# Two encoder layers on one core: weight slots of the output projection freed one by one, gate rows begun after three half gathers, one turn moved behind scores

## The chip, the cores and the metric

One NeuronCore of a Trainium2 chip runs the whole program. The metric is device time in microseconds (us) of one execution; lower is better. TensorE's two clock levels are 1.2 and 2.4 GHz; the profile gives the granted clock as a share of the higher one.

## What is computed

A trunk of two layers over 256 tokens of width 1024, all in float32. Cut to what matters:

```python
for layer in range(2):
    h = rmsnorm(x, mix_norm[layer])
    x = x + (mixer_ab(h) if layer % 2 == 0 else mixer_c(h))   # attention, then output projection
    h = rmsnorm(x, ffn_norm[layer])
    x = x + hier_moe(h)     # one group of 4, then 2 of its 8 experts, SwiGLU, weighted sum
# mixer_ab: 8 heads of dilated windows merged, 8 heads in a band of +-128 with a sink; query/key norm, ALiBi
# mixer_c : 16 query heads on 4 key/value heads, query/key norm, rotary positions, dense softmax
```

The weights of all 32 experts of both layers are read, 1 MB for each of gate, up and down: 192 MB of the 233.6 MB that the program moves.

## The kernel before, in words

**Weights.** Every weight block is a *unit* of 1 MB (128 partitions of 2048 floats), numbered in the order of use: in layer 0, 9 units of input projection (0 to 8), 4 of output projection (9 to 12), 96 of experts (13 to 108); in layer 1, 6, 4 and 96 more (109 to 114, 115 to 118, 119 to 214). SyncE's queue (SP) loads them strictly in this order, one DMA per unit, and a load waits until the last tenant of its slot is done. There are 19 ring slots, and 6 more that serve as slots while attention doesn't need their memory: four in `shared`, one in `xT`, one in `heads`. `place_units()` (line 139) hands out the slots at build time: each unit takes the slot with the lowest rank, and ranks stand for the order in which slots come free. Slots of the attention buffers are ranked "norms", "pairs", "input", "attention", then those of the output projection, then "attended" and "stream". `WHERE[n]` holds a unit's slot and whose place it takes; `load()` (line 624) turns this into a wait: for `s_att` (attended heads) where it was "attention", for `s_logit_ps` where it was "stream", for `s_used` (units used, counted in order) where it was a unit.

In both layers seven loads fill the time around the end of attention. In layer 0 they are units 31 ("attention"), 32 to 35 (the slots of the four output units), 36 ("attended") and 37 ("stream"). After them come the four *parted* units 38 to 41: they take the slots of the first batch's gate weights, and `load_part` (line 653) loads them in three parts, a quarter of all four (256 KB each) once gate rows 0 and 1 have been used (`s_part`), a second quarter after gate rows 2 and 3, and the remaining half of each (512 KB) when all gate rows are done.

**Attention.** Heads go in pairs. For each pair: `scores` (line 816) on TensorE (PE), `maxima` on VectorE (DVE), exponentials on ScalarE (ACT), `normalise` on DVE, `turn_prob` (line 835, transposes) on PE, copied by ACT, `prob_values` (line 851) on PE, copied to the attended heads by ACT (`s_att`). The output projection is `project(layer, cp, k)` (line 862), in the text *row (cp, k)*: head pair k into quarter cp of the output, 4 matmul instructions on the page (a float32 matmul counts as two). Its first row in a quarter waits for `residual` of that quarter, an ACT copy of the stream into PSUM (`s_res`). Output unit k // 2 holds the weights of rows k and k+1, so a unit is done after row (3, odd k). `turn(1, 5)` transposes the last slab of query heads, which DVE has rotated (`rotate`, line 1463) and ACT copies out (`take_heads`, line 1197).

**Order.** `ORDER_0` and `ORDER_1` are lists written by hand. PE, ACT and DVE each walk the same list and do their share of every entry. `LAST_ROWS` closes both: residual 3, rows (3,0) to (3,2), turn_prob 7, rows (3,3) to (3,5), prob_values 7, row (3,6); `router` (line 890) then issues rows (0,7), (1,7), (2,7), four token transposes, row (3,7), the other transposes and the router's logits.

**Experts.** Eight batches of four experts. A batch gathers its 128 slots of tokens by matmul with a one-hot matrix, multiplies by gate and up weights in rows of 128 input features (`rows_of`, 8 rows each), by the down weights, and scatters. In the first batch of a layer the gather is cut in four pairs of chunks, `gather_two(q)` (line 1036, 8 instructions: two chunks for each of two token tiles), each taken out of PSUM by DVE at line 1652 before the gate rows that need it: pairs 0 and 1, gate rows 0 and 1, pair 2, rows 2 and 3, pair 3, rows 4 to 7.

Of the kernel before, what the change touches and what calls it, by code (L numbers as in the profile page):

```python
# [16 lines left out]
NT = SEQ // P  # L17
# [3 lines left out]
PAIRS = HEADS // 2  # L21
# [117 lines left out]
def place_units():  # L139

    free = {s: (-1, None) for s in range(LOW)}
    loads = [-1] + [0] * ATTENDED
    where = []
    for layer in range(2):
        outs, experts = first_unit(layer, "out"), first_unit(layer, "experts")
        until = (("stream", "attention", "pairs", "norms"), ("stream", "norms", "attention", "norms"))[layer]
        order = {"norms": outs - 0.9, "pairs": outs - 0.8, "attention": outs - 0.5, "stream": experts - 0.4}  # L150
        high = {LOW + i: (order[what], what) for i, what in enumerate(until)}
        high[ATTENDED] = (experts - 0.45, "attended")
        high[INPUT] = (outs - 0.7, "input")
        for n in range(first_unit(layer, "in"), experts + PER_ROUND):
            may = dict(free)
            if experts <= n < experts + PER_ROUND - LOW:
                may.update(high)
            s = min(may, key=lambda k: (may[k][0], k))
            loads[s] += len(PART_ENDS) if may[s][1] in PARTED else 1
            where.append((s, loads[s], may[s][1]))  # L160
            seen = experts - 0.5 if outs <= n < experts else n
            (high if s >= LOW else free)[s] = (seen, n)
    return where

# [4 lines left out]
def hybrid_moe_kernel(nc, xT_d, small_d, bias_d, rope_d, ab_in, ab_out, c_in, c_out, gate_d, up_d, down_d, out_d):  # L169
    with ExitStack() as ctx:  # L170
# [347 lines left out]
        def each(what, *indices):  # L518
            return [(what, i, 0) for i in indices]
# [31 lines left out]
            + each("turn_prob", 2) + each("scores", 3) + each("turn", 4) + rows((0, 1), (1, 0))  # L551
            + each("prob_values", 2) + each("normalise", 3) + rows((1, 1)) + each("norm", 4)
            + each("turn_prob", 3) + each("scores", 4) + rows((0, 2)) + each("prob_values", 3)
            + each("normalise", 4) + each("rotate", 5) + rows((1, 2), (0, 3))
            + each("turn_prob", 4) + each("turn", 5) + each("residual", 2) + each("scores", 5) + each("prob_values", 4)
            + each("normalise", 5) + rows((1, 3), (2, 0))
            + each("turn_prob", 5) + each("scores", 6) + rows((2, 1), (0, 4)) + each("prob_values", 5)
            + each("normalise", 6) + rows((2, 2), (2, 3))
            + each("turn_prob", 6) + each("scores", 7) + rows((1, 4), (2, 4), (0, 5)) + each("prob_values", 6)
# [181 lines left out]
        def _(pe):  # L741
# [120 lines left out]
            def project(layer, cp, k):  # L862
# [6 lines left out]
                for c in (2 * cp, 2 * cp + 1):  # L869
                    ins = pe.matmul(bank2(Y[cp], 2)[:, c % 2, :], w[:, k % 2, c * P:(c + 1) * P], attT[:, k, :],  # L870
                                    start=False, stop=(k == PAIRS - 1 and c % 2 == 1), skip_group_check=True)
                if k == PAIRS - 1:
                    ins.then_inc(*((s_used, OUTS) if cp == 3 else (s_proj, 1)))

            def warm_up(b, src, count):

# [140 lines left out]
            def batch(rd, step, place):  # L1017
# [15 lines left out]
                    if t == NT - 1:  # L1033
                        ins.then_inc(sig.gather_ps, 1)

                def gather_two(q):
                    for t in range(NT):
                        if q == 0:
                            pe.wait_ge(sig.onehot, NT * g + t + 1)
                        b, half = FIRST_BANK[q]  # L1040
                        for c in range(2):
                            at = (2 * q + c) * P
                            ins = pe.matmul(bank2(b, 4)[:, 2 * half + c, :], tokens[:, t, at:at + P], onehot[:, t, :],  # L1043
                                            start=(t == 0 and c == 0), stop=(t == NT - 1), skip_group_check=True)
                    ins.then_inc(s_first_ps, 1)

                def rows_of(stage, c):
                    for j in range(BATCH):
# [6 lines left out]
                first = sig is main and place == 0  # L1055
                if first:
                    gather_two(0)
                    gather_two(1)
                else:
                    for half, t in ((0, 0), (0, 1), (1, 0), (1, 1)):  # L1060
                        gather(half, t)
# [4 lines left out]
                for c in range(NC):  # L1066
# [4 lines left out]
                    ins = rows_of(0, c)  # L1071
                    if first and (c + 1) * DFF in PART_ENDS[:-1]:
                        ins.then_inc(s_part, 1)
                    if first and c in (1, 3):
                        gather_two(2 + c // 2)
                ins.then_inc(sig.used, STAGE)
                if first:
                    pe.sem_inc(sig.gather_ps, 2)
# [729 lines left out]
```

## Time and profile before

| | |
|---|---|
| median of three runs | 644.33 us (642.72 to 644.75) |
| the profiled execution | 643.38 us, of which the span on the core is 641.4 us |
| PE, DVE, ACT busy | 89%, 34%, 22% of the span |
| bytes moved | 233.6 MB, mean 364 GB/s |
| mean granted TensorE clock | 0.961 |

The span runs from the first to the last instruction; 2.0 us lie around it. PE's 89% is a share of busy time and says nothing of which engine sets the end. Pages and views cut the span in slices: GB/s in a slice of about 420 is the most that is seen anywhere in this program.

### The profile page before, as it was taken

To read this page: it belongs to the slowest core of one execution; us is meant where nothing else is said; L and a number is where in the kernel's file an instruction comes from. 1 tells how busy PE (TensorE), PEld (TensorE's weight loads), DVE (VectorE), ACT (ScalarE), POOL (GpSimd) and SP (SyncE) were. 2 spreads that over 40 slices of the span, in tenths; PEclk is the share of its full clock that TensorE was granted. 3 is DMA by queue.
4 is the path that set the end of the run, shared out by engine and by line. 5 is a ranking of instruction groups with operands and counts; after the bars stand their busy time and mean duration, and the time that the engine had idled before them with its cause. 6 is when DMAs were issued, how large, how long until landed. Compare 5 with 4: busy or idle time off the path is not lost.

```text
span 641.4 us, 12030 instructions
## 1 busy us (share of the span) xinstructions
PE 572.3 (89%) x4984; PEld 410.6 (64%) x4984; DVE 215.8 (34%) x723; ACT 139.4 (22%) x359; POOL 6.1 (1%) x25
## 2 busy tenths in 40 slices
PE   8999999999999698667989999999999969866896
PEld 7888776785566365353758876788556636535373
DVE  4234446162232122020326686406223212202041
ACT  2143445231101000000131365613110100000011
POOL 0100000000000000000010000000000000000000
PEclk9999999999999989798999999999999998979699
DMA  8999936299999999999999992419999999999994
GB/s 329 423 417 417 416 141 209 91 371 378 419 419 420 419 419 420 421 420 421 421 415 421 420 421 116 195 43 368 382 420 419 420 420 418 420 422 420 419 422 192
DMA packets 37934, 233.60 MB, mean 364 GB/s; under 512 B 4208, under 2 KB 4336, under 8 KB 11760
## 3 DMA queue, kind: packets, MB, share of 16 engines
q1 hardware_dynamic: 34992, 227.49, 86.6%
q10 hardware_dynamic: 2880, 5.24, 2.3%
q8 instruction: 44, 0.72, 0.5%
q14 instruction: 18, 0.15, 0.1%
HBM read 231.67 MB, written 1.05 MB: 363 GB/s over the span
## 4 chain that ended last, share of the span: by engine, by line
PE 68%; DMA 20%; DVE 4%; issue 3%; ACT 2%; SPq 2%; DVEq 0%; ACTq 0%
DMA ring<-in_moe_w_down 13%; PE banks L1050 13%; PE banks L784 13%; PE banks L870 7%; PE banks L1030 6%; PE banks L1103 6%; PE banks L1113 6%; DMA ring<-in_moe_w_up 5%; PE banks L830 2%; PE banks L759 2%; SPq L651 2%; PE banks L847 2%; PE banks L858 2%; DMA desk<-in_bias 1%; PE banks L1043 1%
## 5 line engine op out<-in xcount | busy, mean ns | idle before, releaser
L1050 PE MATMUL banks<-ring,desk 128*32 128x256 f32 x1408 | 110.4, 398 | 20.1 <-DMA ring<-in_moe_w_up 10.9
L784 PE MATMUL banks<-ring,hT 128*128 128x256 f32 x416 | 94.6, 382 | 0.0
L1050 PEld LDWEIGHTS banks<-ring,desk 128*32 128x32 f32 x1408 | 57.2, 115 | 55.4 <-issue 30.3
L784 PEld LDWEIGHTS banks<-ring,hT 128*128 128x128 f32 x416 | 77.3, 190 | 13.2 <-issue 3.6
L1030 PE MATMUL banks<-desk,hT 128*128 128x128 f32 x448 | 56.8, 289 | 10.0 <-issue 10.0
L1103 PE MATMUL banks<-ring,desk 128*32 128x512 f32 x416 | 55.3, 640 | 10.9 <-DMA ring<-in_moe_w_down 6.2
L1030 PEld LDWEIGHTS banks<-desk,hT 128*128 128x128 f32 x448 | 56.4, 205 | 11.3 <-issue 10.7
L870 PE MATMUL banks<-heads,ring 128*128 128x256 f32 x256 | 61.9, 387 | 1.2 <-ACT heads L1242 1.2
L1050 PE MATMUL banks<-shared,desk 128*32 128x256 f32 x352 | 55.4, 413 | 0.0
L870 PEld LDWEIGHTS banks<-heads,ring 128*128 128x128 f32 x256 | 46.4, 190 | 13.8 <-issue 6.6
L1113 PEld LDWEIGHTS banks<-desk 128*128 128x128 f32 x224 | 41.4, 190 | 17.1 <-issue 12.0
L1113 PE MATMUL banks<-desk 128*128 128x256 f32 x224 | 52.1, 386 | 0.0
L1315 ACT ACTIVATE desk<-banks 128x256 f32<-128x256 f32 x16 | 6.1, 383 | 183.1 <-PE banks L1050 183.0
L1660 DVE TENSOR_TENSOR desk<-banks,small 128x512 f32<-128x512 f32 x28 | 19.4, 692 | 76.8 <-PE banks L1030 76.8
L1103 PEld LDWEIGHTS banks<-ring,desk 128*32 128x32 f32 x416 | 14.0, 116 | 38.4 <-issue 31.2
L1701 DVE TENSOR_TENSOR desk<-banks,desk 128x256 f32<-128x256 f32 x14 | 5.9, 425 | 93.8 <-PE banks L1050 93.8
L1703 DVE COPY desk<-banks 128x512 f32<-128x512 f32 x14 | 9.7, 692 | 82.4 <-PE banks L1103 82.4
L1050 PEld LDWEIGHTS banks<-shared,desk 128*32 128x32 f32 x352 | 26.6, 119 | 8.1
L1050 PE MATMUL banks<-xT,desk 128*32 128x256 f32 x96 | 26.6, 440 | 0.0
L1516 DVE CUSTOM_DVE_ANT_0 shared<-banks,desk 128x256 f32<-128x256 f32 x32 | 12.8, 423 | 37.2 <-PE banks L830 25.8
L1320 ACT ACTIVATE desk<-banks 128x256 f32<-128x256 f32 x14 | 5.4, 383 | 85.9 <-PE banks L1094 85.9
L830 PE MATMUL banks<-shared,heads 64*128 64x256 f32 x128 | 18.1, 402 | 0.0
(191 smaller groups left out, 640.1 us busy)
## 6 DMA issues: line engine op xcount, KB each, us to landing
ring<-in_moe_w_down SPq DMA_DIRECT2D x58, 1024.0 KB, 27.0
ring<-in_moe_w_gate SPq DMA_DIRECT2D x46, 1024.0 KB, 27.0
ring<-in_moe_w_up SPq DMA_DIRECT2D x42, 1024.0 KB, 26.9
shared<-in_moe_w_up SPq DMA_DIRECT2D x14, 1024.0 KB, 20.7
ring<-in_ab_w_in SPq DMA_DIRECT2D x8, 1024.0 KB, 18.5
shared<-in_moe_w_gate SPq DMA_DIRECT2D x8, 1024.0 KB, 18.1
xT<-in_moe_w_up SPq DMA_DIRECT2D x6, 1024.0 KB, 22.7
ring<-in_c_w_in SPq DMA_DIRECT2D x6, 1024.0 KB, 23.8
```

Of the source, the lines that this page charges most:

```text
L651: sp.dma_start(ring_of(n), src).then_inc(s_unit[s], 16)
L759: ins = pe.matmul(bank2(SLAB_BANK[layer][0], NT)[:, t, :], hT[:, c, t * P:(t + 1) * P], slab_weights(layer, 0)[:, c, :], start=(c == 0 and ...
L784: ins = pe.matmul(bank2(SLAB_BANK[layer][s], NT)[:, t, :], hT[:, c, t * P:(t + 1) * P], w[:, c, :], start=(c == 0 and t == 0), stop=(c == ...
L830: ins = pe.matmul(bank2(r, NT)[:, t, :], heads[rows, i, t * P:(t + 1) * P], keysT[rows, kt, :], start=(t == 0), stop=True, skip_group_chec ...
L847: ins = pe.transpose(bank2(2 + r, NT)[:, c, t * P:(t + 1) * P], prob[:, r, t, c * P:(c + 1) * P], ident)
L858: ins = pe.matmul(bank(4)[r * HD:(r + 1) * HD, 0:SEQ], values[layer][:, c, cols[r]:cols[r] + HD], probT_of(layer, i)[:, r, c, :], start=(c ...
L870: ins = pe.matmul(bank2(Y[cp], 2)[:, c % 2, :], w[:, k % 2, c * P:(c + 1) * P], attT[:, k, :], start=False, stop=(k == PAIRS - 1 and c % 2 ...
L1030: ins = pe.matmul(bank(2 + half)[:, c * P:(c + 1) * P], tokens[:, t, half * HALF + c * P:half * HALF + (c + 1) * P], onehot[:, t, :], star ...
L1050: ins = pe.matmul(bank((4, 0)[stage])[j * SLOTS:(j + 1) * SLOTS, 0:DFF], gathered[:, c, j * SLOTS:(j + 1) * SLOTS], w[:, c, :], start=(c = ...
L1103: ins = pe.matmul(bank(2 + half)[j * SLOTS:(j + 1) * SLOTS, :], hiddenT[:, k, j * SLOTS:(j + 1) * SLOTS], w[:, k, half * HALF:(half + 1) * ...
L1113: ins = pe.matmul(bank2(Y[c // 2], 2)[:, c % 2, :], outputs[:, c * P:(c + 1) * P], scatter, start=False, stop=(c % 2 == 1), skip_group_che ...
L1660: V.tensor_tensor(gathered[:, 4 * h:4 * h + 4, :], bank2(2 + h, 4), gains[:, 2 * rd.layer + 1, 4 * h:4 * h + 4].unsqueeze(2) .to_broadcast ...
```

## The change

Three edits. First, each unit of the output projection is reported as used after its last row in quarter 3, where before all four were reported after row (3,7); the planner ranks the first three of these slots ahead of "attention". In layer 0, units 31, 32 and 33 then take the slots of output units 0 to 2, unit 34 the "attention" memory, unit 35 the slot of the last output unit; in layer 1 units 137 to 141 go the same way. All other units keep their slots. Second, in each layer's first batch the second pair of chunks is gathered for token tile 0 only before gate rows 0 and 1, and for tile 1 after them. Third, in layer 1 row (0,3) and turn 5 stand behind scores 5, with residual 2 behind them.

```diff
@@ place_units @@
-            seen = experts - 0.5 if outs <= n < experts else n
+            seen = n
+            if outs <= n < experts:
+                seen = experts - 0.5 if n == experts - 1 else outs - 0.6 + 0.01 * (n - outs)
@@ ORDER_1 @@
-            + each("normalise", 4) + each("rotate", 5) + rows((1, 2), (0, 3))
-            + each("turn_prob", 4) + each("turn", 5) + each("residual", 2) + each("scores", 5) + each("prob_values", 4)
-            + each("normalise", 5) + rows((1, 3), (2, 0))
+            + each("normalise", 4) + each("rotate", 5) + rows((1, 2))
+            + each("turn_prob", 4) + each("scores", 5) + rows((0, 3)) + each("turn", 5) + each("residual", 2)
+            + each("prob_values", 4) + each("normalise", 5) + rows((1, 3), (2, 0))
@@ project @@
-                if k == PAIRS - 1:
-                    ins.then_inc(*((s_used, OUTS) if cp == 3 else (s_proj, 1)))
+                if cp == 3:
+                    if k % 2:
+                        ins.then_inc(s_used, 1)
+                elif k == PAIRS - 1:
+                    ins.then_inc(s_proj, 1)
@@ gather_two @@
-                def gather_two(q):
-                    for t in range(NT):
+                def gather_two(q, *tiles):
+                    for t in tiles or range(NT):
...
-                    ins.then_inc(s_first_ps, 1)
+                    if t == NT - 1:
+                        ins.then_inc(s_first_ps, 1)
@@ batch @@
                     gather_two(0)
-                    gather_two(1)
+                    gather_two(1, 0)
...
-                    if first and c in (1, 3):
-                        gather_two(2 + c // 2)
+                    if first and c == 1:
+                        gather_two(1, 1)
+                        gather_two(2)
+                    elif first and c == 3:
+                        gather_two(3)
```

## Rows read from the trace of the kernel before

**Rows 1.** The page, part 2: bytes moved in 40 equal slices of the span.
```profile
GB/s 329 423 417 417 416 141 209 91 371 378 419 419 420 419 419 420 421 420 421 421 415 421 420 421 116 195 43 368 382 420 419 420 420 418 420 422 420 419 422 192
```
**Rows 2.** Chain that ended last, in time: start us, us, what.
```profile
297.79 27.96 DMA ring<-in_moe_w_down
...
545.47 57.34 DMA ring<-in_moe_w_down x2
602.95 6.49 PE banks L1103 x32
```
**Rows 3.** Windows: from:to, us, busy by engine, clock, DMA share, GB/s.
```profile
602.00:608.00 6.00, 5.05 (x24) 1.36 (x28) 0.00 (x0) 0.60 (x1) 0.00 (x0) 0.50 1.01 422
```
**Rows 4.** SP's queue, layer 0: start us, us of issuing, what, count.
```profile
125.25 0.33 SPq L651 DMA_DIRECT2D shared<-in_moe_w_up  x1
129.78 0.33 SPq L651 DMA_DIRECT2D ring<-in_moe_w_up  x1
...
134.65 0.33 SPq L651 DMA_DIRECT2D shared<-in_moe_w_gate  x1
143.70 1.28 SPq L660 DMA_DIRECT2D ring<-in_moe_w_gate  x3
...
148.74 1.71 SPq L660 DMA_DIRECT2D ring<-in_moe_w_gate  x3
```
**Rows 5.** Windows of the same stretch of layer 0.
```profile
115.00:126.00 11.00, 11.00 (x59) 9.08 (x58) 0.01 (x1) 1.47 (x4) 0.00 (x0) 1.00 0.00 1
126.00:130.00 4.00, 4.00 (x24) 3.52 (x23) 1.39 (x2) 0.81 (x2) 0.00 (x0) 1.00 0.74 262
130.00:132.00 2.00, 2.00 (x21) 1.95 (x19) 1.92 (x4) 2.00 (x7) 0.00 (x0) 1.00 0.55 119
132.00:146.00 14.00, 13.09 (x125) 11.32 (x125) 9.02 (x48) 2.96 (x8) 0.00 (x0) 1.00 1.01 426
146.00:150.00 4.00, 4.00 (x68) 2.60 (x70) 2.04 (x7) 0.92 (x1) 0.00 (x0) 1.00 0.95 324
```
**Rows 6.** Chain in layer 0, around the last rows and the first gather.
```profile
114.08 6.24 PE banks L870 x28
...
121.19 2.59 PE banks L870 x12
...
140.54 2.10 PE banks L1043 x16
```
**Rows 7.** Timeline, DVE: taking the first gathered pair (idle before, releaser).
```profile
141.78 0.42 DVE L1652 TENSOR_TENSOR desk<-banks,small 128x256 f32<-128x256 f32 x1 [0.54 <-PE banks L1043]
```
**Rows 8.** SP's queue, layer 1: the same two issues.
```profile
434.42 0.33 SPq L651 DMA_DIRECT2D ring<-in_moe_w_up  x1
...
448.33 1.28 SPq L660 DMA_DIRECT2D ring<-in_moe_w_gate  x3
```
**Rows 9.** Timeline of layer 1's attention: start us, us, engine, line, what, idle before.
```profile
396.77 0.62 DVE L1535 TENSOR_SCALAR shared<-shared,rowinv 128x256 f32<-128x256 f32 x2
396.86 1.13 PE L870 MATMUL banks<-heads,ring 128*128 128x256 f32 x4 [0.37 <-ACT heads L1242]
...
397.83 1.04 PE L847 MATMUL banks<-small,shared 128*128 128x128 f32 x8
...
399.64 1.16 PE L809 MATMUL banks<-small,desk 128*128 128x128 f32 x8 [0.77 <-DVE desk L1491]
...
401.47 0.60 ACT L1257 ACTIVATE banks<-xT 128x512 f32<-128x512 f32 x1
...
401.80 1.08 PE L858 MATMUL banks<-shared 128*64 128x256 f32 x8
...
401.96 1.29 DVE L1508 TENSOR_REDUCE negmax<-banks 128x2 f32<-128x512 f32 x2 [2.38 <-PE banks L830]
...
404.50 0.40 ACT L1242 ACTIVATE heads<-banks 128x256 f32<-128x256 f32 x1
...
406.11 1.14 PE L830 MATMUL banks<-shared,heads 64*128 64x256 f32 x8
```

## The prediction

> **What bounds the kernel now.** First the page's slices of bytes moved [rows 1]. Out of 40 slices most stand at 415 to 423 GB/s; the weak ones are the first, the sixth to tenth, the 25th to 29th and the last. So transfers run flat out from about 145 us on, until layer 1's attention has filled every slot, stop there, and run flat out again to the end. Then the chain that ended last [rows 2]: each layer's experts end behind a long DMA piece (27.96 us, and 57.34 us for two), after which only PE work is left. From 602.95 us to the end the chain is PE's own, started by a landing. The third view, SP's queue beside the windows around the end of attention [rows 4, 5], shows where the stream restarts. Late in a layer PE waits for units, which come at 12 of 1.049 MB for a batch of experts, 30.0 us at 420 GB/s. Hence the rule for this kernel: a microsecond is saved if the moment from which the transfers never pause again comes earlier with the same bytes behind it; or if PE's work ahead of that moment shortens.
>
> **Edit 1, slots given up row by row.** Layer 0. Before, unit 31 is issued at 125.25, when the last head pair is attended, and units 32 to 36 from 129.78 on, after row (3,7); unit 37 at 134.65 [rows 4]. In the windows [rows 5] nothing moves from 115 to 126, and 126 to 130 moves 4 x 262 = 1048 KB, one unit. At 420 GB/s a unit takes 2.50 us; it is over by about 129.3, so its full rate began as if at 126.8, 1.55 us after the issue. For the second burst: 238 KB by 132.0 is 0.57 us, a start at 131.43, 1.65 us after 129.78. I take 1.6 us from issue to full rate.
>
> When are the slots free after the change? The 28 instructions from 114.08 are seven rows at 0.89 us [rows 6], four of ORDER_0 and (3,0) to (3,2). Row (3,1) ends 6 x 0.89 later, at 119.4. The twelve from 121.19 are (3,3) to (3,5): they end at 122.1 and 123.8. So units 31, 32, 33 are issued at 119.5, 122.1, 123.8. Each moves in 2.5 us: full rate from 121.1, and the third is over by 128.7. Unit 34 (issued 125.3, attention) follows to 131.2, units 35 and 36 (129.8) to 136.4, unit 37 (134.65) to 138.9. Three transfers have moved 10 to 12 us ahead.
>
> But the eighth transfer is the first quarter of the parted units, and that waits for gate rows 0 and 1: issued at 143.70 [rows 4]. Nothing in this edit moves it. Before, the backlog hid this wait: units 32 to 37 are 6.291 MB; 0.238 moved by 132 and 14 x 426 = 5.964 MB by 146 [rows 5], so they end at 146.2. A quarter issued at 143.70 would flow from 145.3. After the change DMA idles from 138.9 and restarts at 145.3: **0.9 us gained, not the 7.5 us of three units.** The idle time only moves from before the burst to behind it.
>
> **Edit 2, gate rows earlier.** Sixteen gather instructions take 2.10 us [rows 6], a half pair (4) 0.525. The first pair ends at 141.6, and DVE has taken it from 141.78 to 142.20 [rows 7]. Before, PE covers that with the whole second pair, to 142.64. After, the half pair ends at 142.12 and PE waits for DVE until about 142.3. Rows 0 and 1, and with them the first quarter's issue, come 0.35 us earlier, at 143.35. The 4 instructions and their weights only move; the 0.15 us that PE waits reaches gate rows 2 to 7, and SP's second and third parts (issue 148.74, full rate 150.5). Two quarters of four units at the 324 GB/s of 146 to 150 [rows 5] take 6.5 us, 144.9 to 151.4, so these issues stay covered; cover gone, they would cost their own 0.15 us. DVE's router weights fall between pairs 1 and 2 and have 1 us of room. Together edits 1 and 2 move the unbroken stream from 146.2 to 144.95: **-1.25 us in layer 0**. Bounds: if the small first quarter takes 1 us longer than a whole unit to reach full rate, +0.25 remains; if it flowed at once on issue, 2.85.
>
> Layer 1 repeats the pattern: its two issues lie 13.91 us apart, against 13.92 in layer 0 [rows 8, 4]. So again **-1.25**.
>
> Here a page bears on the 1.6 us. The windows show a unit issued at 125.25 moving, in 126 to 130, all its bytes [rows 5]; the first are there inside a microsecond, the full rate is not. By that, the trace agrees with the Trainium skill, "DMA: Bandwidth & Descriptors", section "Latency and other measured facts", which puts the first byte of a DMA of this queue about 0.6 us behind the issue. Were 0.6 us also the whole delay of the quarter, the sum would be 1.0 us better in each layer, -2.25 instead of -1.25.
>
> **Edit 3, turn 5 behind scores and a row.** Layer 1, before [rows 9]: PE waits 0.37 us for row (0,3), runs turn_prob 4 in one go (397.83), then waits 0.77 us for DVE's rotation, turns from 399.64, and only then does scores 5 (8 instructions, done at 401.8) and prob_values 4 (from 401.80), which ends at 402.8; each of these three groups of 8 takes 0.9 to 1.1 us. DVE stood idle 2.38 us for those scores. After: row (1,2) is over by 396.5; turn_prob 4 does its first half at once and its second when DVE has normalised the second head (396.77 + 0.62 = 397.4), so it ends at 397.9. Scores 5 to 399.0 (1.06), row (0,3) to 399.85 (its attended pair is long there), turn 5 to 400.75 with the rotation ready at 399.6, prob_values 4 to 401.75. That is 1.05 us earlier.
>
> What is late next? DVE reaches the maxima of pair 5 at 399.65 (it rotates until then), 2.3 us earlier than 401.96. ACT's four exponentials ended 2.54 us behind that start (404.50 is the next instruction); now at 402.2. Behind them on ACT: take_heads 5 (0.6) and residual 2 (0.6, line 1257), ready at 403.4, where it was at 402.1. Row (2,0) waits for it: (1,3) is done at 402.65, (2,0) runs 403.45 to 404.35, turn_prob 5 to 405.2, scores 6 from 405.2. Before, scores 6 began at 406.11. So 0.15 of the 1.05 is given back: **-0.9 us**. Unit 136, queued behind residual 2's second copy, is issued 1.2 us later, ahead of a pause of the transfers (the 27th slice moves 43 GB/s [rows 1]), which covers it; with that cover gone it would be the start of the stream and cost its 1.2 us. PE then runs to the restart without a pause in this stretch, so the restart comes 0.9 us earlier. Bounds: 0 (ACT one microsecond later still) and -1.3 (no wait at row (2,0), and turn_prob 5's second half ready too).
>
> **The sum.** -1.25 - 0.9 - 1.25 = -3.4 us. Rounded for small losses -3.3: span 641.4 to 638.1, this execution's 643.38 to 640.1. The median of the runs shown lies 0.95 above the profiled one, so the forecast is 644.33 - 3.3 = **641.0 us**. About 0.3% (1.9 us) is what a measurement of this kernel can tell from no change.
>
> **Rivals.**
> *A, the slots' whole gain.* Three units ahead by 7.5 us in each layer: 644.3 - 15 - 0.9 = 628.4. For it: the diff frees three slots 6 to 10 us earlier. Against it: the eighth transfer's wait. 0.03.
> *B, a quicker restart.* If the quarter flows 0.6 us after its issue, 2.25 in each layer: -5.4, 638.9. For it: four small transfers enter idle engines. Against: the slow first windows of both bursts. 0.09.
> *C, the cold restart eats edit 1.* 0.25 in each layer and 0.9: -1.4, 642.9. For it: the quarters moved at 324 GB/s even behind a full backlog [rows 5]; with none, the first may be slower. 0.15.
> *D, edit 3 gives nothing* (ACT's residual copy holds row (2,0) a microsecond longer): -2.5, 641.8. 0.13.
> *E, slower: the clock.* From 602.95 the 32 instructions of line 1103 take 6.49 us, at the granted clock 0.50 (1.2 GHz), after PE had waited for data [rows 2, 3]; at twice the clock they would take 3.2. Everything behind them to the end is on PE. If the shift of transfers against PE leaves the low level on for two more stretches of work like this one, 6.5 us are added, less 3.3: +3.2, 647.5. It turns slower than before from 3.3 us on, one such stretch. Against it: transfers and PE shift together once PE waits on data, so the pattern should be carried along. A page speaks for its being possible: the Trainium skill, "TensorE: Matmul & The Clock Gate", "What's actually happening", says throttled is the default state and activity releases it; the trace agrees, 0.50 behind a wait [rows 3]. 0.07, of which most is a real loss.
> *Forecast* -2.5 to -4.3: 0.53.
>
> **How the numbers follow.** Range: from B's 638.9, with its own scatter 638.4, to C's 642.9 with the scatter of medians, 643.6; outside lie A and E and tails, under 2 in 10. The likeliest case alone is 640.0 to 641.9. Faster by over 0.3% (under 642.4): forecast, A, B, most of D: 0.70. Same: C, part of D, mild E: 0.22. Slower: 0.08.
>
> **What the profile after would show.** Ring loads issued near 119.5, 122.1, 123.8 and bytes in the windows from 121; a pause of some 6 us about 139 to 145 where there was none; the first quarter's issue near 143.35, and the same three signs in layer 1; scores 5 of layer 1 before turn 5, scores 6 about 0.9 us earlier relative to the layer's start; layer 0's last landing about 1.25 us earlier. Wrong would be: no pause behind unit 37 (A), first bytes of the quarter late (C), a low granted clock in the last 30 us (E), or PE waiting over a microsecond at row (2,0) (D).

## The result, and the profile after

| | before | after |
|---|---|---|
| median of 20 executions, us | 644.24 | 642.75 |
| profiled execution's span, us | 641.4 | 640.7 |
| mean granted TensorE clock | 0.961 | 0.965 |

The ratio is 0.998 with a 95% interval of 0.9974 to 0.9987, which is 0.8 to 1.7 us less; the medians differ by 1.5 us. One execution of the kernel before, in the slow state, took 739.15 us; it is counted in the median, and the ratio is of fast runs alone. The forecast was 641.0 us, 3.3 us less. The time lies in the forecast's range and the direction is right, but the gain is less than half of what was said.

First the page of the changed kernel, part 2: bytes moved in 40 slices, to set against [rows 1].
```profile
GB/s 329 421 417 420 415 143 208 225 291 327 421 419 420 418 419 421 420 420 422 419 416 420 420 419 122 198 173 287 341 421 419 421 418 420 420 422 420 421 420 188
```
Slices 8 to 10 stood at 91, 371, 378 and are now 225, 291, 327; 27 to 29 stood at 43, 368, 382 and are now 173, 287, 341. What came earlier in the eighth was mostly taken from the next two.

SP's queue in layer 0 of the changed kernel (start us, us of issuing, what, count), to set against [rows 4].
```profile
119.93 2.93 SPq L653 DMA_DIRECT2D ring<-in_moe_w_up  x2
124.26 0.33 SPq L653 DMA_DIRECT2D ring<-in_moe_w_down  x1
125.70 0.33 SPq L653 DMA_DIRECT2D shared<-in_moe_w_down  x1
...
135.09 0.33 SPq L653 DMA_DIRECT2D shared<-in_moe_w_gate  x1
143.91 1.28 SPq L662 DMA_DIRECT2D ring<-in_moe_w_gate  x3
...
146.46 1.28 SPq L662 DMA_DIRECT2D ring<-in_moe_w_gate  x3
...
149.41 1.34 SPq L662 DMA_DIRECT2D ring<-in_moe_w_gate  x3
```
In this profile everything up to 115 us is already 0.45 us later than in the one of before: the last rows' first 28 instructions begin at 114.53 instead of 114.08 [rows 6]. So layer 0 is read from the issue of unit 37, 135.09 here and 134.65 before. With that offset the three early units are where they were forecast (119.5, 122.1 and 123.8 plus 0.45: the group of two begins at 119.93, its second ends at 122.86, the third is issued at 124.26). The first quarter is issued 8.82 us behind unit 37, where it was 9.05: 0.23 us gained, where 0.35 was forecast. The second quarter is issued at 146.46, and was at 145.79; less the offset it is 0.22 us later.

Windows of the changed kernel (columns as in [rows 3]): what was moved when.
```profile
115.00:126.00 11.00, 11.00 (x59) 9.08 (x58) 0.46 (x2) 1.92 (x4) 0.00 (x0) 1.00 0.47 168
...
140.00:144.00 4.00, 3.44 (x35) 2.58 (x34) 1.96 (x8) 0.00 (x0) 0.00 (x0) 1.00 0.09 37
...
145.00:155.00 10.00, 8.98 (x136) 5.25 (x138) 3.59 (x14) 2.32 (x4) 0.00 (x0) 1.00 0.94 301
...
162.00:325.00 163.00, 137.75 (x1492) 89.35 (x1491) 36.22 (x98) 13.13 (x32) 0.00 (x0) 0.94 1.01 420
...
444.00:448.00 4.00, 3.44 (x35) 2.58 (x34) 1.86 (x8) 0.00 (x0) 0.00 (x0) 1.00 0.20 80
449.00:459.00 10.00, 8.98 (x135) 5.21 (x137) 3.52 (x13) 2.33 (x4) 0.00 (x0) 1.00 0.93 306
```
The same stretches of the kernel before, which behind a restart carried more.
```profile
145.00:155.00 10.00, 8.98 (x136) 4.97 (x132) 2.73 (x9) 2.32 (x4) 0.00 (x0) 1.00 0.99 347
...
162.00:325.00 163.00, 135.94 (x1494) 88.02 (x1497) 36.63 (x99) 13.11 (x32) 0.00 (x0) 0.94 1.01 420
...
449.00:459.00 10.00, 8.98 (x136) 5.25 (x138) 2.90 (x9) 2.32 (x4) 0.00 (x0) 1.00 0.99 354
```
Three things are to be seen. From 115 to 126 us 1.85 MB move where nothing did. From 140 to 144 the queue runs dry (nothing at all moves from 142 to 144, and 0.03 MB by 145; the pause was forecast from 139). And from 145 to 155, when the parted units come, 301 GB/s flow where 347 did: 0.46 MB less in ten microseconds. From 162 on both kernels move 420.

How large is the lead then? One window of 43 us is laid in each kernel around the same piece of work, from 17 us ahead of unit 37's issue (unit 142's in layer 1) to 26 us behind it. The two of before:
```profile
117.65:160.65 43.00, 41.06 (x362) 31.43 (x361) 16.58 (x66) 10.16 (x22) 0.00 (x0) 1.00 0.77 296
422.28:465.28 43.00, 41.06 (x362) 31.44 (x361) 16.58 (x66) 10.16 (x22) 0.00 (x0) 1.00 0.77 298
```
and of after:
```profile
118.09:161.09 43.00, 40.91 (x361) 31.32 (x360) 16.58 (x66) 10.17 (x22) 0.00 (x0) 1.00 0.81 302
421.99:464.99 43.00, 40.91 (x361) 31.31 (x360) 16.58 (x66) 10.17 (x22) 0.00 (x0) 1.00 0.81 303
```
6 GB/s by 43 us are 0.26 MB, 5 are 0.22 MB. At 420 GB/s these are **0.61 and 0.51 us of lead**, where 1.25 and 1.25 had been forecast. Windows laid in the same way in other kernels of the experiments below say how far single profiles can be trusted. With edit 1 (the change again, edits 1 and 2, edit 1 alone) the leads are 0.92, 0.61 and 0.82 us in layer 0 and 0.10, 0.31 and 0.41 in layer 1, so one lead is good to some 0.4 us. The rate behind the restart, in the ten microseconds that begin 10 us behind unit 37's issue (unit 142's in layer 1), separates better: 302 to 318 GB/s in layer 0 and 286 to 306 in layer 1 in the four profiles with edit 1, 338 to 347 and 320 to 354 in three without it (before, edit 3 alone, short units).

Did layer 0's lead reach the end of the layer, as forecast? The chain of the kernel before has its last transfer of layer 0 in [rows 2], over at 325.75. After it layer 1's first product of the input projection begins here:
```profile
332.44 7.15 PE banks L759 x32
```
The same two places of the changed kernel:
```profile
298.28 28.01 DMA ring<-in_moe_w_down
...
332.99 7.14 PE banks L761 x32
```
The landing is at 326.29, 0.54 us later, and layer 1 begins 0.55 us later. Less the offset of 0.44 us at unit 37, that is 0.1 us later, and not 1.25 earlier. In a repeat of the change it is 0.35 us earlier. The sign that was forecast isn't there; what the lead of layer 0 is worth at the layer's end is within the scatter of single profiles.

Gather and gate rows in the chain of the changed kernel (start us, us, what), to set against [rows 6].
```profile
140.98 1.22 PE banks L1048 x8
...
142.22 0.44 DVE desk L1661
...
142.79 1.07 PE banks L1056 x16
143.86 1.53 PE banks L1048 x12
145.39 1.00 PE banks L1056 x16
146.39 1.09 PE banks L1048 x8
147.48 5.36 PE banks L1056 x96
```
The chain now goes over DVE, as forecast: PE waits for the first pair to be taken out, and rows 0 and 1 start 1.81 us behind the gather, before 2.10. The half pair that was put off stands behind them (12 instructions instead of 8), and all later gate rows are later by it.

Edit 3, timeline of the changed kernel in layer 1 (start us, us, engine, line, what, idle before), to set against [rows 9].
```profile
398.58 1.14 PE L832 MATMUL banks<-shared,heads 64*128 64x256 f32 x8
...
400.06 1.28 DVE L1517 TENSOR_REDUCE negmax<-banks 128x2 f32<-128x512 f32 x2
...
400.62 1.05 PE L811 MATMUL banks<-small,desk 128*128 128x128 f32 x8
...
403.89 0.73 PEld L872 LDWEIGHTS banks<-heads,ring 128*128 128x128 f32 x4 [0.55 <-ACT banks L1266]
...
405.82 1.13 PE L832 MATMUL banks<-shared,heads 64*128 64x256 f32 x8
```
Scores 6 begin at 405.82 and began at 406.11; this profile is 0.55 us late where layer 1 starts (332.99 against 332.44), so edit 3 gained 0.84 us. The wait of row (2,0) for residual 2 is there, 0.55 us.

### The profile page after: what moved, and what is told of

Its sections match the earlier page's. It is cut to its first block, busy times and chain, and to the rows that moved or that the text cites. A ratio compares the mean times of both kernels' runs of the same rounds, so it can differ in the third digit from the quotient of the medians.

```text
span 640.7 us, 12030 instructions
## 1 busy us (share of the span) xinstructions
PE 574.4 (90%) x4984; PEld 413.5 (65%) x4984; DVE 215.7 (34%) x723; ACT 139.6 (22%) x359; POOL 6.2 (1%) x25
## 3 DMA queue, kind: packets, MB, share of 16 engines
HBM read 231.67 MB, written 1.05 MB: 363 GB/s over the span
## 4 chain that ended last, share of the span: by engine, by line
PE 62%; DMA 24%; SPq 4%; DVE 4%; issue 3%; ACT 2%; DVEq 0%; ACTq 0%
PE banks L786 13%; PE banks L1056 12%; DMA ring<-in_moe_w_up 9%; DMA ring<-in_moe_w_down 9%; PE banks L872 8%; PE banks L1112 5%; PE banks L1035 5%; PE banks L1122 5%; SPq L653 4%; DMA xT<-in_moe_w_up 4%; PE banks L761 2%; PE banks L832 2%; PE banks L849 2%; PE banks L860 2%; DMA desk<-in_bias 1%
## 5 line engine op out<-in xcount | busy, mean ns | idle before, releaser
L1056 PE MATMUL banks<-ring,desk 128*32 128x256 f32 x1472 | 115.1, 394 | 15.2 <-DMA ring<-in_moe_w_up 8.5
L1056 PEld LDWEIGHTS banks<-ring,desk 128*32 128x32 f32 x1472 | 60.8, 113 | 48.3 <-issue 22.9
L1112 PE MATMUL banks<-ring,desk 128*32 128x512 f32 x384 | 57.7, 663 | 18.6 <-DMA ring<-in_moe_w_down 7.0
L1056 PE MATMUL banks<-shared,desk 128*32 128x256 f32 x288 | 53.8, 407 | 0.0
L1112 PEld LDWEIGHTS banks<-ring,desk 128*32 128x32 f32 x384 | 15.5, 119 | 51.3 <-issue 44.2
L1056 PEld LDWEIGHTS banks<-shared,desk 128*32 128x32 f32 x288 | 25.3, 117 | 8.1
L1112 PE MATMUL banks<-shared,desk 128*32 128x512 f32 x48 | 25.1, 673 | 0.0
L1056 PE MATMUL banks<-xT,desk 128*32 128x256 f32 x96 | 25.0, 420 | 0.0
```

The lines of the kernel that those rows point to most:

```text
L1056: ins = pe.matmul(bank((4, 0)[stage])[j * SLOTS:(j + 1) * SLOTS, 0:DFF], gathered[:, c, j * SLOTS:(j + 1) * SLOTS], w[:, c, :], start=(c = ...
L1112: ins = pe.matmul(bank(2 + half)[j * SLOTS:(j + 1) * SLOTS, :], hiddenT[:, k, j * SLOTS:(j + 1) * SLOTS], w[:, k, half * HALF:(half + 1) * ...
```

## The experiments

All medians are of 5 to 12 executions; three kernels were executed once, which is said there. The times of the kernel before were taken on the same chip in the same batch.

| run | median, us | before, us | ratio, 95% interval |
|---|---|---|---|
| edit 3 alone | 643.40 | 644.14 | 0.9984 (0.9972 to 0.9996) |
| edits 1 and 2 | 643.38 | 644.14 | 0.9990 (0.9978 to 1.0002) |
| edit 1 alone | 643.79 | 644.14 | 0.9991 (0.9979 to 1.0002) |
| short units | 641.49 | 644.14 | 0.9953 (0.9937 to 0.9969) |
| halves on the change | 646.54 | 643.99 | 1.0036 (1.0017 to 1.0054) |
| halves on before | 646.35 | 643.99 | 1.0033 (1.0019 to 1.0047) |
| eighths on the change | 644.82 | 643.99 | 1.0005 (0.9994 to 1.0016) |
| parts laid out in one piece | 641.82 | 643.92 | 0.9965 (0.9952 to 0.9978) |
| gate rows read elsewhere | 643.13 | 644.09 | 0.9987 (0.9974 to 1.0001) |
| two queues, on the change | 638.97 | 643.98 | 0.9920 (0.9902 to 0.9937) |
| two queues and parts in one piece, on the change | 639.55 | 643.98 | 0.9921 (0.9905 to 0.9938) |
| two queues, on the change, again | 638.75 | 643.82 | 0.9929 (0.9917 to 0.9942) |
| two queues, on before | 643.01 | 643.82 | 0.9989 (0.9980 to 0.9998) |
| the change again | 642.73 | 643.98 | 0.9978 (0.9966 to 0.9989) |

### Which edit, and does a lead reach the end?

Edit 3 alone is the ORDER_1 part of the diff. Edits 1 and 2 are the rest of it.

> The kernel before with the new order of layer 1 alone (row (0,3), turn 5 and residual 2 behind scores 5). Both theories give the same: the traces of before and after put this edit at 0.84 us by the start of scores 6, and the stream of transfers restarts by that much earlier, so -0.8 to -0.9 us, 643.4 for a median of 644.2. If it gives -1.5 us, all of the change's gain is this edit and the other two give nothing at all.

> The change without its new order: slots given up one by one and the gate rows after three half gathers. 'Full start' (the prediction): -2.5 us, 641.7. 'Thin restart' (small pieces into an empty queue flow at under 300 GB/s and give back what the earlier start won): -0.6 us in all, at most -1, 643.4 or more. The trace should again show a pause in the transfers of some 4 to 6 us behind unit 37 and some 290 GB/s in the first 8 us after it.

Measured: -0.74 for edit 3, -0.76 for edits 1 and 2 where the forecast had said -2.5. The interval of edits 1 and 2 reaches from -1.4 to +0.1 us, so it does not exclude that they change nothing, but it excludes -2.5. The missing time is in the transfers' part. Edit 1 without edit 2 (`gather_two(1)` whole again):

> Edit 1 alone, gate rows as before. 'Full start': -0.9 us in each layer, -1.8, 642.4. 'Thin restart': the first quarter is issued where it was before, but into an empty queue: 0 to -0.3 us, or even a loss of a few tenths, 644.0 to 644.5.

It gave -0.35, with an interval that does not exclude no change at all, but excludes the -1.8 of 'full start'. Its leads in the windows (0.82 and 0.41 us) are no smaller than those of edits 1 and 2 together (0.61 and 0.31), so what edit 2 adds isn't shown by any run. Then the bound itself: the kernel before, one unit per layer loaded by half, so that 0.52 MB (1.25 us at 420 GB/s) are missing in each layer and nothing else moves.

```diff
+                if n in SHORT:   # unit 30 of each layer's experts
+                    sp.dma_start(ring_of(n)[:, 0:D], src[:, 0:D]).then_inc(s_unit[s], 16)
+                    return
```


> The kernel before, in each layer one unit of the second batch (an up weight) is loaded only by its first half, so 0.524 MB less per layer behind the restart; the numbers of one expert are changed by it. It takes 1.25 us off the stream of each layer (524 KB at 420 GB/s), as much as the prediction gave edits 1 and 2. If the stream sets the end everywhere, as both 'full start' and 'thin restart' have it, the time falls by 2.5 us, 641.7. If a lead in the stream is lost on the way to the layer's end ('lost later'), it falls by under 1 us.

-2.65 (-4.1 to -2.0): a lead of 1.25 us in each layer does reach the end. So the stream sets the end, and the change did not make the lead that it was said to make.

### Why the parted units come slowly

On the change and on the kernel before, two parts instead of three (`PART_ENDS = (UNIT // 2, UNIT)`), then four on the change, the first two an eighth each:

> The changed kernel, the four parted units loaded in two parts of 512 KB (after gate rows 0 to 3, and after all) instead of 256, 256 and 512 KB. The stream restarts 2.5 us later in each layer. 'Full start' holds that this costs 2.5 us a layer less the gap it had: +4 us or more, 647. 'Thin restart' holds that the first quarter brings next to nothing because it moves at under 300 GB/s: +0 to +1.5 us, 643 to 644.3.

> The kernel before with the same two parts of 512 KB. Its backlog lasts to 146.2 and the first half would flow from 147.5. 'Full start': 1.3 us of pause in each layer, +2.6, 646.8. 'Thin restart': the pause is paid back by 4.2 MB at 420 instead of 360 GB/s (10.0 against 11.6 us): -0.6 to +0.5, 643.6 to 644.7.

> The changed kernel, the first quarter of the parted units cut in two: 128 KB of each after gate row 0, 128 KB after row 1, then 256 and 512 KB. The stream restarts 0.5 us earlier, with four more DMAs of 0.43 us of SP's time each and rows of 1 KB. 'Full start': -1.0 us, 641.7. 'Thin restart': still smaller pieces, 0 to +1.5 us.

Halves cost 3.8 us over the change and 2.4 over before. Both times, 646.54 and 646.35, lie near what 'full start' gave (647 and 646.8) and far from 'thin restart', which had held that the first quarter brings next to nothing: it brings a good deal, though it moves slowly. The windows of the first show that the halves' restart is later (one microsecond after another, from 146: 16, 33, 221, 274, 229 GB/s), and that a piece of twice the size does not make it fast. Eighths restart at 144 instead of 145 and end some 2 us behind the change. The windows of the ten microseconds, halves on the change, then eighths on the change:
```profile
145.00:155.00 10.00, 8.98 (x136) 5.55 (x138) 4.02 (x15) 2.20 (x4) 0.00 (x0) 1.00 0.67 200
```
```profile
145.00:155.00 10.00, 8.98 (x134) 5.11 (x136) 3.39 (x12) 2.33 (x4) 0.00 (x0) 1.00 0.78 226
```
Here the earlier first piece was worth nothing, as what follows it moves no faster.

Small pieces in the middle of a full stream: on the kernel before, units 42 to 49 in quarters, 148 to 155 in halves, each still in its turn.

```diff
+                if n in PIECES:
+                    w = UNIT // PIECES[n]
+                    for k in range(PIECES[n]):
+                        sp.dma_start(ring_of(n)[:, k * w:(k + 1) * w], src[:, k * w:(k + 1) * w])\
+                            .then_inc(s_unit[s], 16)
+                    return
```


> The kernel before; eight whole units right behind the parted ones are loaded in pieces: in layer 0 (units 42 to 49) each as four DMAs of 256 KB with rows of 2 KB per partition, in layer 1 (units 148 to 155) each as two of 512 KB with rows of 4 KB. It measures pieces by themselves, in a stretch where the queue is long. 'Thin pieces' (the pieces themselves are slow): 290 to 350 GB/s over the 8.4 MB of layer 0, 20 us instead of 20.0 at 420 becomes 24 to 29, and something between for layer 1. 'Empty queue' (pieces are slow only where nothing is queued behind them): about 420 GB/s in both.

A single execution, 646.51. The window in it, where before moves 419 with whole units:
```profile
165.00:175.00 10.00, 8.98 (x144) 4.79 (x148) 2.65 (x8) 1.04 (x3) 0.00 (x0) 1.00 1.05 386
```
386 with quarters; 408 with halves, from 470 to 480 in layer 1, where before has 419. Size costs something under a full queue, but not enough for 301. The same pieces issued column by column over four units, as the parted ones are:

> The kernel before with the same 32 quarters (layer 0) and 16 halves (layer 1) of eight whole units as in the run of small pieces, but issued as the parted units are: the same columns of four units one after the other, then the next columns. Under a full queue, away from any pause. 'Same columns' (rows of 2 or 4 KB that all engines read at one place of an 8 KB pitch are slow in HBM when several pieces in a row do so): 280 to 330 GB/s over that stretch instead of about 400. 'Empty queue': about 400 again, since the queue is full.

A single execution, 647.08, and the same 386: the order of the columns is no cause. Then quarters into an idle queue, with no other transfer under way: units 29 to 31 in quarters, in layer 1 134 to 136 in halves and 137 in quarters, with the same edit.

> The kernel before; the units that are loaded into an idle queue during attention come in pieces: in layer 0 units 29, 30 and 31 as four quarters of 256 KB each, in layer 1 units 134 to 136 as two halves each and 137 as four quarters. PE is busy with attention then and reads none of these slots. Control: unit 31 of the kernel before, one whole unit into an idle queue, moves 82, 238, 418 and 311 KB in its four microseconds. 'Empty queue' (small pieces with nothing behind them are slow by themselves): quarters at some 300 GB/s, a unit over 5 us or more, halves between. 'Slots being read' (the pieces are slow only where they are written into slots that PE is reading, or while PE runs gate rows): 385 to 420 GB/s, as whole units. Time of the kernel: no change, 643.5 to 645.

A single execution, 645.78. Its windows around two of the lonely units, then those of before with whole units:
```profile
104.00:105.00 1.00, 1.00 (x6) 0.87 (x6) 0.85 (x5) 0.00 (x0) 0.00 (x0) 1.00 0.84 277
105.00:106.00 1.00, 1.00 (x8) 0.57 (x8) 0.87 (x4) 0.97 (x4) 0.00 (x0) 1.00 1.05 332
106.00:107.00 1.00, 1.00 (x10) 0.52 (x7) 0.75 (x4) 1.00 (x6) 0.00 (x0) 1.00 0.92 285
...
112.00:113.00 1.00, 1.00 (x6) 0.88 (x5) 0.83 (x5) 1.00 (x5) 0.00 (x0) 1.00 0.83 229
```
```profile
105.00:106.00 1.00, 1.00 (x8) 0.48 (x8) 0.71 (x5) 1.00 (x6) 0.00 (x0) 1.00 1.00 426
106.00:107.00 1.00, 1.00 (x7) 0.60 (x4) 0.91 (x4) 1.00 (x5) 0.00 (x0) 1.00 0.99 418
...
112.00:113.00 1.00, 1.00 (x6) 0.59 (x6) 0.71 (x4) 1.00 (x6) 0.00 (x0) 1.00 0.95 401
```
A whole unit reaches 401 to 467 GB/s in its full microseconds (the 467 in layer 1), its quarters 229 to 332. This is about the restart's rate, away from the restart. By the bytes, a unit in quarters is over some 4.7 to 5.2 us behind its first issue, a whole one 4.1 to 4.2. Layer 1's six halves in a row lose less: they made 377 GB/s over 7 us, where the whole units made 407.

### What it is not

Are the slots slow to fill because gate rows 2 to 7 still read them? On the change, these rows of the first batch read the up weights instead.

```diff
+                        other = sig is main and place == 0 and stage == 0 and c >= 2
+                        w = rd.weights(place, 1 if other else stage, j).rearrange("p (c n) -> p c n", c=NC)
...
+                if first:
+                    rd.arrived(pe, step, place, 1)
```


> The changed kernel, but in each layer's first batch the gate rows 2 to 7 read the up weights (other slots, long landed) instead of the gate weights, so the numbers of four experts change; PE's instructions, waits and the loads are the same, only the slots into which the parted pieces are written are no longer read at the time. 'Slots being read': the 10 us behind the restart go from about 300 to 385 GB/s or more, -1.5 us a layer, 640 or less. 'Empty queue': still about 300, 642.7.

643.13, and 283 GB/s from 145 to 155: no. (The second part of the edit makes PE wait for the up weights, which had landed long before.) Is it the layout, since a quarter of a unit's columns is 2 KB in each of 128 rows of 8 KB? On the change, the parted units are laid out in memory with each part in one piece.

```diff
-                sp.dma_start(ring_of(n)[:, cols], src[:, cols]).then_inc(s_unit[s], 16)
+                lo, hi = cols.start * P, cols.stop * P
+                piece = src.rearrange("p n -> (p n)")[lo:hi].rearrange("(p n) -> p n", p=P)
+                sp.dma_start(ring_of(n)[:, cols], piece).then_inc(s_unit[s], 16)
```


> The changed kernel; the parted units lie in HBM with their three parts one behind the other, each contiguous (a permutation when the arrays are laid out), so that a piece is read as one run of 256 or 512 KB instead of 128 rows at a pitch of 8 KB. Nothing else differs. 'Rows at a pitch' (the pieces are slow because of how they lie in HBM): the 10 us at about 300 GB/s become 7.5 at 400, -1 to -2.5 us per layer at most, 640.5 to 641.8 for a changed kernel of 642.75. 'Empty queue' or slots that PE is reading at the time: no difference, 642.7.

641.82, 0.9 us under the change, and the two ratios' intervals just overlap; the restart in layer 0 stays at 304 GB/s, that of layer 1 moves 336 where the change has 306 and its repeat 286. The layout isn't the main cause, though a small part of it can't be ruled out.

### What it is: one queue with little ahead of it

The parted units are shared between two queues: j = 0 and 1 are issued by SP, j = 2 and 3 by ACT, which has little else to do there. Bytes, pieces, slots and waits are the same.

```diff
-                                for j in range(STAGE):
-                                    load_part(n + j, expert_unit(k + j), part)
+                                for j in (0, 1):
+                                    load_part(sp, n + j, expert_unit(k + j), part)
@@ act, ahead of its first wait of the layer's first batch @@
+                if sig is main and place == 0:
+                    for part in range(len(PART_ENDS)):
+                        for j in (2, 3):
+                            load_part(act, *parted_unit(rd.layer, j), part)
```


> The changed kernel; of the four parted units two are loaded by SP's queue as before and two by ACT's queue (six DMAs of each layer move there), same pieces, same waits. 'Too little in flight': with two queues each engine has two pieces to work at, and the 10 us behind the restart flow at 350 to 420 GB/s instead of 300; -1 us a layer, 641 for a changed kernel of 642.75. 'Each small piece is slow, whatever stands beside it': 300 as before, 642.7.

> The same two queues, and the three parts of each parted unit contiguous in HBM as in the run of contiguous parts (641.8). If both help and add up: 640.5 to 641.5; if only the layout counts: 641.8.

638.97, with the other layout on top 639.55: 3.8 us under the change in the same batch, 5.0 under before. The windows of it, whose 17 us ahead of unit 37 begin at 118.08:
```profile
118.08:161.08 43.00, 40.91 (x361) 31.32 (x360) 16.56 (x66) 10.17 (x22) 0.00 (x0) 1.00 0.81 316
...
145.00:155.00 10.00, 8.98 (x136) 5.25 (x138) 3.57 (x14) 2.33 (x4) 0.00 (x0) 1.00 1.00 367
...
420.24:463.24 43.00, 40.92 (x361) 31.32 (x360) 16.56 (x66) 10.16 (x22) 0.00 (x0) 1.00 0.82 307
```
367 GB/s where one queue made 301; the lead over before in layer 0 is 20 by 43 us, 0.86 MB or 2.0 us. The two queues issue their first quarters together, at 143.90 and 144.30, where SP alone issued the fourth at 145.23. Is the earlier issue all of it? In single microseconds, the change:
```profile
146.00:147.00 1.00, 1.00 (x14) 0.68 (x7) 0.28 (x1) 0.00 (x0) 0.00 (x0) 1.00 0.94 279
147.00:148.00 1.00, 1.00 (x17) 0.71 (x19) 0.43 (x1) 0.00 (x0) 0.00 (x0) 1.00 0.86 270
```
and with two queues:
```profile
146.00:147.00 1.00, 1.00 (x14) 0.69 (x7) 0.27 (x1) 0.00 (x0) 0.00 (x0) 1.00 1.01 365
147.00:148.00 1.00, 1.00 (x17) 0.70 (x19) 0.42 (x1) 0.00 (x0) 0.00 (x0) 1.00 1.00 375
```
The first four quarters, 1.05 MB, are issued by 145.7 in both. With one queue only 0.31 MB of them had moved by 146 and 0.86 MB by 148, so issued bytes were waiting all that time, and they flowed at 279 and 270 GB/s. So it is not the issuing alone. In a repeat, the ten microseconds that begin 10 us behind unit 37's issue move 372 GB/s (this run 368, the change 302 and its repeat 318).

Is this just a better kernel, whatever the change? The same edit on the kernel before, beside a second run of it on the change:

> The kernel before, with none of the change, and the parted units on two queues (SP and ACT) as in the fastest run so far (639.0). 'In flight' (a second queue lifts the pieces' rate at an idle restart, and less where a backlog is still running): -0.5 to -2 us, 642 to 643.5; what is then left to the run of change and two queues, 3 to 4.5 us, is what edits 1 to 3 are worth with a restart that flows, near the forecast 3.3. 'A second queue is worth 3.8 us anywhere' (an effect that has nothing to do with the restart): 640.2.

> The change with two queues once more beside it, on the same chip: 0.992 of the kernel before, 638.5 to 640.

On before it gives -0.8, on the change another -4.0 (642.75 to 638.75). In this pair the three edits of the change are worth 643.01 - 638.75 = 4.3 us, as against 1.5 with one queue; the forecast was 3.3. The kernel before has a backlog in SP's queue when the parts come, so the parts' thin flow costs it less; the change took this backlog away. The change with two queues is the fastest of all kernels here, 5.1 us under before (ratio 0.9929).

The profiles can be split at three places that all kernels have: unit 37's issue, the start of layer 1, unit 142's issue. The distances in us, up to the end of the span:

| profile | 37's issue to layer 1 | layer 1 to 142's issue | 142's issue to the end |
|---|---|---|---|
| before | 197.79 | 106.84 | 202.12 |
| edit 3 alone | 198.03 | 106.00 | 203.17 |
| edits 1 and 2 | 197.34 | 106.85 | 201.35 |
| the change | 197.90 | 106.00 | 201.71 |
| the change again | 197.44 | 105.98 | 201.87 |
| two queues, on the change | 196.18 | 105.98 | 200.66 |
| the same again | 195.52 | 105.99 | 200.56 |

The middle column is edit 3, 0.84 to 0.86 us in every profile that has it. The outer two hold the restarts; they scatter by half a microsecond and more, and two queues shorten them by about 1.8 and 1.2 us against the change.

> The changed kernel once more, beside the two, on the same chip: 0.998 of the kernel before, 642.3 to 643, and the same trace: a pause to 144 or 145 us and about 300 GB/s for 10 us after it.

642.73: the change's own time repeats.

## Why the prediction missed the size

**What bounds the kernel.** Right: short units moved the time by 2.65 us for 2.5 us of bytes.

**Edit 1, the slots.** The times of issue were right, and so was the point that made the forecast 0.9 us and not 7.5: the eighth transfer waits for gate rows, and the idle time moves behind the burst. It is there, 37 GB/s from 140 to 144. Rival A is out. What was said of the time that then remains, 0.9 us a layer, is part of the failed step: edit 1 alone measured -0.35 us for -1.8.

**Edit 2.** Gate rows 0 and 1 came 0.29 us earlier relative to the gather and the first issue 0.23, where 0.35 was forecast. The later issues moved back by 0.22 us, for 0.15.

**The failed step** is the one that turned an earlier start into a lead of the same size: "Together edits 1 and 2 move the unbroken stream from 146.2 to 144.95: -1.25 us in layer 0", with "Two quarters of four units at the 324 GB/s ... take 6.5 us, 144.9 to 151.4" behind it. It took the parted units' rate over from a stretch in which other transfers had still stood in the queue. Without the backlog the rate fell to 301 and 306 GB/s over ten microseconds, from 347 and 354. Not all of that fall was unforeseen, as the window of before begins with 1.2 us of backlog: by the prediction's own rates (324 for two quarters, 420 behind them, 426 ahead) the window from 145 to 155 would hold 3.41 MB after and 3.59 MB before. Measured are 3.01 and 3.47. That is 0.28 MB or 0.7 us more missing after than before, about what the forecast lead of layer 0 lacks (0.61 us instead of 1.25). So 1.25 us of earlier start became 0.61 and 0.51 us of lead. The sum then reads 0.84 + 0.61 + 0.51 = 2.0 us, against 1.5 measured (0.8 to 1.7); the forecast's was 3.4. The row that should have warned was in the prediction itself: 324 GB/s in [rows 5], the parted units' first microseconds, against 426 just ahead of them. The sum used it as a price; rival C read it as a sign that the pieces might be slower with nothing ahead of them, and was given 0.15.

**Edit 3.** Right, 0.84 measured in the trace and 0.74 between the medians, for 0.9; the 0.55 us wait at row (2,0) was forecast at 0.8. Rival D is out.

**The rivals.** C came nearest, 642.9 with a chance of 0.15, and by nearly its own mechanism: it said that the first quarter would reach its rate 1 us later, and what happened is that all parts flowed thinner. B, the quicker restart, had half its condition and none of its gain. By 146 us the first quarters had moved 0.31 MB, as if their 300 GB/s had begun at 145.0, which is 1.1 us behind the issue, where the forecast took 1.6 and B 0.6. (The quarter's first bytes are seen some 0.9 us behind its issue, those of unit 31 in the kernel before some 0.75, both a little later than the 0.6 that the prediction quotes.) The thin rate behind it ate more than that start won. E, the clock, did not turn the change slower: from 600 us to the end the granted clock is 0.91, and was 0.90. What it does elsewhere is below.

**What stays open.** Two queues move more at the restart than one. Whether one queue is held by the time from one piece to the next or by how many pieces it has under way was not told apart, and how much of the gain is the earlier issue wasn't measured by itself. The two queues' 4 us are accounted for in the main, not in full. The windows of the first run give 1.4 us more lead than the change in layer 0 and 0.4 in layer 1, together 1.8. Those of the repeat give more:
```profile
118.63:161.63 43.00, 40.91 (x361) 31.32 (x360) 16.57 (x66) 10.16 (x22) 0.00 (x0) 1.00 0.81 318
420.14:463.14 43.00, 40.92 (x361) 31.32 (x360) 16.55 (x66) 10.17 (x22) 0.00 (x0) 1.00 0.83 315
```
That is 1.6 and 1.2 us over the change, together 2.9, and the split above gives 3.0. The last microsecond may be TensorE's clock (0.966 to 0.973 in most of the timed runs of two queues, 0.961 to 0.966 in most of the change's), or the profiles' own scatter; no run here separates them. Nor is it shown where the change's 0.61 us of lead in layer 0 went by the end of that layer.

## What to carry to other kernels

Before you count an earlier start of a transfer stream as gained time, look at what the stream resumes with: a queue that has run dry and restarts with small pieces, each of which waits for its slot, can flow well under its rate for as long as the pieces last (here 301 GB/s for 420), and a backlog that you spent earlier no longer hides it. Take the price of such a restart from a place where the queue really was idle, and not from one where a backlog covered it. If the pieces must be small, try issuing them from two queues before touching the schedule. And compare the forecast signs with the trace at the end of a stage too, not only where the change acts.

## What the runs showed of the hardware

- One queue, idle before: 1 MB units reach 401 to 467 GB/s in their full microseconds, 256 KB pieces 229 to 332. In a full queue: 386 with 256 KB pieces, 408 with 512 KB, 419 with 1 MB.
- Splitting the small pieces over SP's and ACT's queues raised ten microseconds of restart from 301 to 367 GB/s (296 to 349 in the repeats) and took 3.8 to 4.0 us off the kernel. On the kernel before, with a backlog, the edit is worth 0.8 us. By the Trainium skill, "DMA: Bandwidth & Descriptors", section "Issuing engines are not separate DMA queues", issuers on several engines share the same DMA engines and save only the time of issuing. That time is a part here, 0.9 us for the last of four quarters; but while issued bytes were waiting, from 146 to 147, one queue moved 279 GB/s and two moved 365. There the measurement differs, and it decides.

The profiled executions of two kernels were 2.6 and 1.8 us over their own medians (contiguous parts, 644.47; two queues on before, 644.84), and in both the clock is low in the same place, at layer 0's end. Windows of the first of them, then of the changed kernel:
```profile
320.00:332.00 12.00, 11.06 (x124) 6.17 (x116) 0.87 (x3) 1.15 (x3) 1.85 (x8) 0.72 1.02 416
```
```profile
320.00:332.00 12.00, 10.66 (x156) 6.53 (x155) 1.52 (x5) 1.41 (x4) 2.33 (x10) 1.00 1.02 415
```

In the first, 12 us at 0.72 are worth 8.6 us at full speed, with 416 and 415 GB/s moved. From unit 37's issue to the start of layer 1 this profile takes 199.89 us, the change's 197.90, though its lead in the window is no smaller (0.72 us). That low clock costs time where it falls, as rival E had it, fits these figures; no run sets it by itself. It would be a part of the scatter of some 2 us between executions of one kernel, and where the low stretches fall differs between them. So the times of two single profiles, end against end, can't carry a gain under 2 us; medians can, and so can a distance within a stretch whose scatter is known, such as the middle column of the split.
